# Moving sixteen key choices to later gathered rows in a layer with product-key retrieval

## The chip, the core and the metric

The kernel runs on one core of one Trainium2 chip. The metric is device time in microseconds (us) from one launch; the time of the kernel before is the median of three runs. The engines are TensorE (PE in the profile, its weight loads PEld), VectorE (DVE), ScalarE (ACT), GpSimd (POOL) and SyncE (SP, which only issues transfers here). A "q" behind an engine name means its sequencer.

## What is computed

One encoder layer on 512 tokens of width 1024. The first sub-layer (a gated MLP group and a retention group) gives `h`. The second, which matters here, is a product-key retrieval over 16384 single-neuron experts:

```
q = (h @ w_q) -> 8 heads x 2 halves x 128
scores = q . sub_keys                       # 128 keys a half
top_s, top_i = top_k(scores, 16)            # both halves
cand = top_s[0][:, None] + top_s[1][None]   # 16 x 16
best_s, best_pos = top_k(cand, 16)          # 16 experts a head and token
gates = softmax(best_s)
act = gelu(x . u_tab[experts]);  out = sum(gates * act * v_tab[experts])
```

Each token so picks 8 heads x 16 = 128 experts. Then comes a residual and a layer norm.

## The kernel before

**Two ways for the experts.** The 512 tokens are four tiles of 128. For two tiles (256 tokens, the gathered ones) the kernel fetches each token's expert rows by indirect transfers: 256 "rows" n = 0..255, each 128 tokens x 1024 numbers (0.5 MB) of `peer_u` and later the same of `peer_v`. For the other two tiles (the dense ones) TensorE multiplies with all experts, block after block, and a matrix of gates, zero where an expert wasn't chosen, weighs them.

**Choices.** Both kinds need the top 16 of every head. A *unit* is one head of one tile. There are 16 gathered units (`choose_gathered`, L1015) and 16 dense ones (`choose_dense`, L1030), all on VectorE. A dense choice takes two top-16 of 128 scores, the candidate sums (L963), a top-16 of 112 candidates, and ends with an increment of `s_chosen`. It begins with a wait for its key scores (`s_sc`, L1033), which ScalarE writes out (L694) after TensorE's `query` and `keys` jobs. After every fourth dense choice comes one lookup for four (`pruned_positions` and `look_up`, L981 to L1012).

**VectorE's order.** VectorE walks the rows in one loop (L1203). At row n it first makes the choices that `chosen_before(n)` (L47) lists, then `dense_offsets` at n = 54, `dense_gates` at n = 67, the gate round at n = 80, then `product_row(n)` (L1063, the dot product with a `u` row), and from n = 32 on `add_row(n - 32)` (L1084, which adds a weighted `v` row). Of one pass, the order is choices, product, add:

```python
        for n in range(ROWS + LAG):
            for c in chosen_before(n) if n < ROWS else ():
                ...
            if n == 54:
                dense_offsets()
            if n == 67:
                dense_gates()
            if n == ROUND_ROW:
                dve.wait_ge(s_selT, 2)
                ...
            if FIRST_ROWS <= n < ROWS:
                product_row(n)
            if n >= LAG:
                add_row(n - LAG)
```

`LAG` is 32. The gathered unit u is chosen at row 16(u - 2) + 2, so at rows 2, 18, 34, 50, 66, 82 and so on. Before the change the dense ones are chosen at rows 8, 11, 14, ..., 53.

**What an add needs.** The first add of a unit (n = 32 for unit 0, 48 for unit 1, 64 for unit 2, 80 for unit 3) waits in `weights` (L1067) for `s_gel`, the gelu of the unit's sixteen dot products, made by ScalarE (L624). ScalarE works through one list of jobs in order. In that list the gelu of unit 0 stands behind the dense activation job `(0, 2)`, that of unit 1 behind `(0, 9)`, of unit 2 behind `(0, 20)`, of unit 3 behind `(0, 28)` (L170). A dense activation job ("act", L1436) is 32 matmuls of TensorE on one pair of expert blocks (1 MB), and one gelu of ScalarE from PSUM (L704). There are 32 in the first pass. Pairs of blocks come by SyncE into a ring of four (`load_pair`, L487); they are refilled when TensorE has used them.

**What else waits for the choices.** Act job 24 writes over the scores, so ScalarE waits there for `s_chosen` = 16 (L701). Right behind it ScalarE's `gates` job waits for `s_off` of `dense_offsets` (L627). TensorE's `selT` jobs, behind act job 29, wait for `s_gates` of `dense_gates` (L1450); act jobs 30 and 31 stand behind them.

**The gate round.** At row 80 VectorE waits for `s_selT`, splits the gates (L1135), then for 32 groups writes one-hot rows (L1097 to L1104), of which TensorE makes gate tiles (L1462), and multiplies them into the activations (L1147). The first multiplication waits for TensorE, whose gate jobs stand behind act job 31, and for ScalarE's half of the one-hot rows (L607, L609). No row is processed in the round. Behind it TensorE's expert products start (L1301).

**Gathers.** GpSimd issues the gathers in order, `u` row n and `v` row n - 32 in turn, into rings of six rows each. A slot is free when VectorE has used row n - 6 (L556, L566).

Of the kernel before, what the change touches and what calls it, by code (L numbers as in the profile page):

```python
# [5 lines left out]
P = 128  # L6
# [5 lines left out]
PH, TOPK, NK = 8, 16, 128  # L12
# [4 lines left out]
GUNITS = GATHERED * PH  # L17
DENSE = (NT - GATHERED) * P
# [5 lines left out]
LAG = 2 * TOPK  # L24
ROUND_ROW = 80
FIRST_ROWS = 3
QUARTER = HALF // 2
TEAMS = DENSE // 16
SPREAD = ((1, 0), (1, 1))
# [17 lines left out]
def chosen_before(n):  # L47
    units = []
    if n % TOPK == 2 and n // TOPK + 2 < GUNITS:
        units.append(n // TOPK + 2)  # L50
    if n >= 8 and (n - 8) % 3 == 0 and (n - 8) // 3 < DENSE // P * PH:
        units.append(GUNITS + (n - 8) // 3)
    return units


# [20 lines left out]
def static_jobs():  # L76
# [6 lines left out]
    def add(kind, *arg, by):  # L83
        jobs.append((kind, arg, by))
# [107 lines left out]
    def dense_second_half(r, units):  # L192
# [4 lines left out]
        for n in range(HALF):  # L197
            if r == 0 and n >= QUARTER + 1 and (n - QUARTER) % 2:
                m = (n - QUARTER) // 2
                add("team", 1, 0, m, by="act")  # L200
# [40 lines left out]
def layer(nc, x, w_in, sgu_ln_w, sgu_ln_b, sgu_w_s, sgu_b, decay_fwd, decay_bwd, gn_w, w_out, ln1_w, ln1_b,  # L241
# [15 lines left out]
    with ctx:  # L257
# [321 lines left out]
        def _(act):  # L579
# [13 lines left out]
            for kind, arg, by, b, n in JOBS:  # L593
# [116 lines left out]
                elif kind == "team":  # L710
                    _, s, m = arg
                    if m == 0:
                        act.wait_ge(s_vblkd, QUARTER * (s + 1))
                    A.activation(X[:, QUARTER * s:QUARTER * (s + 1), 16 * m:16 * m + 16],
                                 bank.rearrange("p (t i) -> p i t", t=16), ACT.Copy,
# [36 lines left out]
        def _(dve):  # L752
# [184 lines left out]
            def first_norm(t, known=0):  # L937
                fence()
                layer_norm(xh[:, t * D:(t + 1) * D], lnp[:, 0, :], lnp[:, 1, :], s_h, known).then_inc(s_h, 1)
# [119 lines left out]
            def product_row(n):  # L1059

                u, e = divmod(n, TOPK)
                dve.wait_ge(s_u[n % RING], 16 * (1 + n // RING))
                V.tensor_tensor_reduce(out=urow[n % RING], in0=urow[n % RING],  # L1063
                                       in1=xh[:, u // PH * D:(u // PH + 1) * D], scale=1.0, scalar=0.0,
                                       op0=ALU.mult, op1=ALU.add, accum_out=dots[:, u % 4, e:e + 1]).then_inc(s_dot, 1)
# [45 lines left out]
            def team_rows_of(r, s, m):  # L1111

                g = TEAM0[r, s] + m
                keys = grid[:, r * HALF + s * QUARTER:r * HALF + (s + 1) * QUARTER, :]
                V.tensor_tensor(eq16, selT[:, 0, 16 * m:16 * m + 16].rearrange("p (q t) -> p q t", q=4).unsqueeze(
                    2).broadcast_to([P, 4, QUARTER, 4]), keys.unsqueeze(1).broadcast_to([P, 4, QUARTER, 4]),
                    ALU.is_equal)
# [32 lines left out]
            def gated_gelu(n):  # L1150

                b, _ = BANK["act", 1, n]
                if n % TEAMS == 0:
                    dve.wait_ge(s_gx, n // TEAMS + 1)
                dve.wait_ge(s_gl, n + 1)
                x3 = X[:, 2 * n:2 * n + 2, :]
                V.tensor_tensor(x3, ps[:, b, :].rearrange("p (i n) -> p i n", i=2), x3, ALU.mult).then_inc(free[b], 1)
# [38 lines left out]
            first_norm(2)  # L1196
            for n in range(FIRST_ROWS):
                product_row(n)
# [4 lines left out]
            for n in range(ROWS + LAG):  # L1203
                for c in chosen_before(n) if n < ROWS else ():
                    if c < GUNITS:
                        choose_gathered(c)
                    else:
                        choose_dense(c - GUNITS)
# [17 lines left out]
                for k in products_after(n):  # L1226
                    gated_gelu(k)
                if FIRST_ROWS <= n < ROWS:
                    product_row(n)
# [294 lines left out]
```

## Time and profile before

| what | value |
|---|---|
| median of three runs | 1511.4 us (1507.3 to 1514.91) |
| the profiled execution's own time | 1510.52 us |
| its span | 1508.6 us |
| PE busy | 1355.1 us (90%) |
| DVE busy | 1167.1 us (77%) |
| POOL busy | 663.3 us (44%) |
| ACT busy | 381.8 us (25%) |
| bytes moved | 444.25 MB, mean 294 GB/s |

The span is the time from the first to the last instruction. Times in rows are microseconds from its start. In a timeline row an entry in brackets is the idle time of the engine just before the instruction, and what ended it. "PEclk" in the windows is the granted TensorE clock as a share of 2.4 GHz.

### The profile page before, as it was taken

How to read it: one execution, taken by the hardware profiler on the slowest of the kernel's cores; microseconds unless marked ns; L12 is line 12 of the kernel's file. 1: busy time of each engine (PE TensorE's matmuls, PEld its weight loads, DVE VectorE, ACT ScalarE, POOL GpSimd, SP SyncE). 2: the span in 40 equal slices, each digit the busy share in tenths (PEclk: the TensorE clock that was granted, in tenths of full speed). 3: DMA queues.
4: the chain of work that ended last, by engine and by line, in shares of the span. 5: the costliest groups of instructions: out<-in, count | busy, mean ns of one | idle time of the engine just before them, and what ended most of it. 6: DMA issues, size and time to landing. Idle time of an engine off the chain costs nothing.

```text
span 1508.6 us, 18614 instructions
## 1 busy us (share of the span) xinstructions
PE 1355.1 (90%) x6418; PEld 948.9 (63%) x6418; DVE 1167.1 (77%) x2515; ACT 381.8 (25%) x769; POOL 663.3 (44%) x548
## 2 busy tenths in 40 slices
PE   8999989999999996776999799999799999999940
PEld 6787754788888885554444355588688864444410
DVE  5837347668888898769887899989888888666688
ACT  4233010211111011179210446556431110000010
POOL 2253101222443355600456465636365675666572
PEclk9999989999999997765999899999899999999975
DMA  7311524446888889920699998999799999999995
GB/s 238 138 57 56 185 65 142 143 164 202 322 338 346 333 326 382 408 104 1 239 414 414 390 398 348 411 346 394 251 384 383 414 413 414 413 414 413 413 349 211
DMA packets 118285, 444.25 MB, mean 294 GB/s; under 512 B 11568, under 2 KB 24368, under 8 KB 101808
## 3 DMA queue, kind: packets, MB, share of 16 engines
q0 software_dynamic: 73728, 268.47, 46.4%
q1 hardware_dynamic: 43888, 173.56, 29.7%
q8 instruction: 51, 0.84, 0.2%
q10 hardware_dynamic: 576, 1.05, 0.2%
q14 instruction: 42, 0.34, 0.1%
HBM read 440.93 MB, written 2.10 MB: 294 GB/s over the span
## 4 chain that ended last, share of the span: by engine, by line
PE 51%; DMA 15%; DVE 15%; issue 5%; POOL 5%; ACT 4%; DVEq 3%; ACTq 1%; SPq 0%
PE ps L1248 32%; DMA big<-in_peer_v_dram,idx 12%; PE ps L1265 6%; PE ps L1301 6%; DVE y L1084 4%; POOL big L567 3%; DMA big<-in_peer_u_dram,idx 3%; POOL big L557 2%; DVE big L1063 2%; ACT wr L607 2%; ACT wr L609 1%; PE ps L1475 1%; PE ps L1388 1%; ACTq L608 1%; PE ps L1407 1%
## 5 line engine op out<-in xcount | busy, mean ns | idle before, releaser
L557 POOL DMA_INDIRECT big<-in_peer_u_dram,idx x256 | 311.0, 1215 | 573.0 <-DVE dots L1063 475.2
L1084 DVE SCALAR_TENSOR_TENSOR y<-big,wgt,y 128x1024 f32<-128x1024 f32 x256 | 328.2, 1282 | 48.0 <-DMA big<-in_peer_v_dram,idx 34.5
L1063 DVE CUSTOM_DVE_ANT_0 big<-big,xh 128x1024 f32<-128x1024 f32 x256 | 311.6, 1223 | 61.8 <-DMA big<-in_peer_u_dram,idx 33.4
L567 POOL DMA_INDIRECT big<-in_peer_v_dram,idx x256 | 291.3, 1138 | 114.9 <-issue 69.6
L1248 PE MATMUL ps<-xT,big 128*128 128x256 f32 x1024 | 234.0, 387 | 16.6 <-issue 16.5
L1248 PEld LDWEIGHTS ps<-xT,big 128*128 128x128 f32 x1024 | 198.2, 194 | 48.0 <-issue 21.0
L1301 PE MATMUL ps<-big,pool_mem 128*128 128x512 f32 x512 | 226.3, 598 | 0.0
L1301 PEld LDWEIGHTS ps<-big,pool_mem 128*128 128x128 f32 x512 | 97.5, 192 | 119.8 <-issue 119.8
L1301 PE MATMUL ps<-y,pool_mem 128*128 128x512 f32 x256 | 116.1, 605 | 0.8 <-DVEq L1223 0.8
L1248 PE MATMUL ps<-xT,y 128*128 128x256 f32 x512 | 115.3, 384 | 0.0
L1248 PE MATMUL ps<-xT 128*128 128x256 f32 x512 | 114.4, 382 | 0.0
L1301 PE MATMUL ps<-xT,pool_mem 128*128 128x512 f32 x256 | 113.5, 593 | 0.0
L1248 PEld LDWEIGHTS ps<-xT,y 128*128 128x128 f32 x512 | 98.3, 193 | 13.5
L1248 PEld LDWEIGHTS ps<-xT 128*128 128x128 f32 x512 | 97.7, 192 | 13.3
L1248 PE MATMUL ps<-xT,pool_mem 128*128 128x256 f32 (+1 forms) x512 | 99.8, 353 | 1.8 <-ACTq L676 1.5
L1248 PEld LDWEIGHTS ps<-xT,pool_mem 128*128 128x128 f32 x512 | 86.1, 191 | 11.5 <-issue 2.4
L1301 PEld LDWEIGHTS ps<-y,pool_mem 128*128 128x128 f32 x256 | 49.3, 195 | 60.9 <-issue 59.8
L1301 PEld LDWEIGHTS ps<-xT,pool_mem 128*128 128x128 f32 x256 | 48.3, 190 | 59.3 <-issue 59.3
L435 POOL TENSOR_TENSOR weight_parts<-big,weight_parts 128x1024 fp32r<-128x1024 f32 x20 | 49.0, 2472 | 81.5 <-ACT weight_parts L583 81.4
L615 ACT ACTIVATE sel<-iota,gated 128x128 f16<-128x128 f32 x256 | 83.7, 552 | 0.1
L1265 PE MATMUL ps<-weight_parts,x_hi 128*128 128x512 f32 x320 | 81.9, 399 | 1.2 <-ACT weight_parts L583 1.2
L704 ACT ACTIVATE pool_mem<-ps 128x512 f32<-128x512 f32 x32 | 19.1, 597 | 219.4 <-PE ps L1248 147.9
(226 smaller groups left out, 1484.1 us busy)
## 6 DMA issues: line engine op xcount, KB each, us to landing
big<-u_pairs_dram SPq DMA_DIRECT2D x32, 1024.0 KB
big<-v_pairs_dram SPq DMA_DIRECT2D x32, 1024.0 KB
y<-u_pairs_dram SPq DMA_DIRECT2D x16, 1024.0 KB
xT<-u_pairs_dram SPq DMA_DIRECT2D x16, 1024.0 KB
y<-v_pairs_dram SPq DMA_DIRECT2D x16, 1024.0 KB
xT<-v_pairs_dram SPq DMA_DIRECT2D x16, 1024.0 KB
big<-in_w_in_dram SPq DMA_DIRECT2D x24, 512.0 KB, 5.6
pool_mem<-in_peer_w_q_dram SPq DMA_DIRECT2D x12, 1024.0 KB, 6.5
```

The source lines that it names most:

```text
L435: return engine.tensor_tensor(w_lo(g)[:, ks, :], w_full(g)[:, ks, :], w_hi(g)[:, ks, :].bitcast(f32), ALU.subtract)
L557: nc.gpsimd.indirect_dma_start(urow[n % RING], None, peer_u2, bass.IndirectOffsetOnAxis(ap=idx[:, u, e:e + 1], axis=0)).then_inc(s_u[n % R ...
L567: nc.gpsimd.indirect_dma_start(vrow[n % RING], None, peer_v2, bass.IndirectOffsetOnAxis(ap=idx[:, u, e:e + 1], axis=0)).then_inc(s_v[n % R ...
L607: A.activation(four[:, :, t], iota[:], ACT.Abs, bias=minus_key[:, c:c + 1])
L608: A.drain()
L615: A.activation(ohl[:, t // 4, :, t % 4], iota[:], ACT.Abs, bias=minus_key[:, c:c + 1])
L704: A.activation(X[:, i:i + 2, :], bank.rearrange("p (i n) -> p i n", i=2), ACT.Gelu).then_inc(free[b], 1)
L1063: V.tensor_tensor_reduce(out=urow[n % RING], in0=urow[n % RING], in1=xh[:, u // PH * D:(u // PH + 1) * D], scale=1.0, scalar=0.0, op0=ALU. ...
L1084: V.scalar_tensor_tensor(acc_rows[t], vrow[n % RING], wgt[:, u % 2, e:e + 1], acc_rows[t], ALU.mult, ALU.add).then_inc(s_vadd, 1)
L1248: last = T.matmul(dst, lhs(i), rhs(i), start=(i == 0), stop=(i == n - 1))
L1265: last = T.matmul(dst, *((a, b_) if x_left else (b_, a)), start=(n == 0 and k == 0), stop=(n == 2 and k == KC - 1))
L1301: last = T.matmul(acc[a][:, half * 512:(half + 1) * 512], X[:, i, a * P:(a + 1) * P], rows_v[:, half * 512:(half + 1) * 512], start=False, ...
```

## The change

The dense choices begin at row 24 in place of row 8, and come every second row in place of every third: rows 24, 26, ..., 54. Row 54 is that of `dense_offsets`, which stands behind the choices in the loop. Nothing else is touched.

```diff
+CHOICES_ROW = 24
...
-    if n >= 8 and (n - 8) % 3 == 0 and (n - 8) // 3 < DENSE // P * PH:
-        units.append(GUNITS + (n - 8) // 3)
+    if n >= CHOICES_ROW and (n - CHOICES_ROW) % 2 == 0 and (n - CHOICES_ROW) // 2 < DENSE // P * PH:
+        units.append(GUNITS + (n - CHOICES_ROW) // 2)
```

## Rows read from the trace of the kernel before

**Rows 1.** The windows view, engines' busy time by stretch (start:end, length, busy, ...).

```profile
core 0: us, PE busy (x) PEld busy (x) DVE busy (x) ACT busy (x) POOL busy (x), PEclk, DMA share, GB/s
...
419.40:550.00 130.60, 130.60 (x606) 114.95 (x605) 115.00 (x356) 17.71 (x29) 47.22 (x42) 1.00 0.88 332
550.00:584.00 34.00, 23.34 (x101) 19.19 (x99) 31.94 (x50) 1.19 (x2) 25.98 (x26) 0.84 0.98 381
...
655.60:720.80 65.20, 40.52 (x497) 30.97 (x494) 59.83 (x121) 62.77 (x157) 0.00 (x0) 0.50 0.01 4
```

**Rows 2.** VectorE's waits between 293 and 419.6 us (total, times, longest).

```profile
DVE top L943 <- ACTq L695: 17.9, 1, 17.9
```

**Rows 3.** Timeline of ScalarE: its part of act job 2, and the first gelu.

```profile
415.31 0.60 ACT L704 ACTIVATE pool_mem<-ps 128x512 f32<-128x512 f32 x1 [6.31 <-issue]
...
418.93 0.22 ACT L624 ACTIVATE dots<-dots 128x16 f32<-128x16 f32 x1
```

**Rows 4.** Timeline of VectorE at row 32: its weights, the first add, product 33.

```profile
419.18 0.23 DVE L1072 SCALAR_TENSOR_TENSOR wgt<-dots,rsum,best 128x16 f32<-128x16 f32 x1 [1.30 <-ACT dots L624]
419.50 1.28 DVE L1084 SCALAR_TENSOR_TENSOR y<-big,wgt,y 128x1024 f32<-128x1024 f32 x1
420.92 1.23 DVE L1063 CUSTOM_DVE_ANT_0 big<-big,xh 128x1024 f32<-128x1024 f32 x1
```

**Rows 5.** VectorE at the round: last add, splitting, second group, first and last multiplication, row 80.

```profile
630.76 1.28 DVE L1084 SCALAR_TENSOR_TENSOR y<-big,wgt,y 128x1024 f32<-128x1024 f32 x1
...
638.55 0.29 DVE L1135 CAST pieces<-work 128x256 f16<-128x256 f32 x1 [6.51 <-ACTq L723]
...
642.50 0.68 DVE L1104 TENSOR_TENSOR ohi<-work,pieces 128x1024 f16<-128x1024 f16 x1
...
655.60 0.69 DVE L1147 SCALAR_TENSOR_TENSOR pool_mem<-ps,pool_mem 128x512 f32<-128x512 f32 x1 [12.42 <-PE ps L1462]
...
719.98 0.69 DVE L1147 SCALAR_TENSOR_TENSOR pool_mem<-ps,pool_mem 128x512 f32<-128x512 f32 x1 [1.38 <-PE ps L1462]
720.85 1.23 DVE L1063 CUSTOM_DVE_ANT_0 big<-big,xh 128x1024 f32<-128x1024 f32 x1 [0.18 <-issue]
```

**Rows 6.** VectorE around one dense choice, and around a choice with its lookup.

```profile
447.75 1.28 DVE L1084 SCALAR_TENSOR_TENSOR y<-big,wgt,y 128x1024 f32<-128x1024 f32 x1
...
455.00 1.23 DVE L1063 CUSTOM_DVE_ANT_0 big<-big,xh 128x1024 f32<-128x1024 f32 x1 [0.20 <-issue]
...
461.28 1.28 DVE L1084 SCALAR_TENSOR_TENSOR y<-big,wgt,y 128x1024 f32<-128x1024 f32 x1
...
475.72 1.22 DVE L1063 CUSTOM_DVE_ANT_0 big<-big,xh 128x1024 f32<-128x1024 f32 x1
```

**Rows 7.** Timeline of VectorE: dense offsets and the end of the dense gates.

```profile
549.75 0.17 DVE L1043 COPY dsum<-gated 128x16 f32<-128x16 f32 x1
...
597.25 0.42 DVE L1056 TENSOR_TENSOR gated<-gated,dsum 128x256 f32<-128x256 f32 x1
```

**Rows 8.** Timeline of TensorE: the starts of act jobs 0 and 25, first and last selT transposes.

```profile
394.38 7.07 PE L1248 MATMUL ps<-xT,y 128*128 128x256 f32 x32
...
567.05 3.40 PE L1248 MATMUL ps<-xT,big 128*128 128x256 f32 x15
...
623.17 0.27 PE L1451 MATMUL ps<-ident,sel 128*128 128x128 f32 x1
...
628.86 0.37 PE L1453 MATMUL ps<-ident,gated 128*128 128x128 f32 x1 [0.96 <-issue]
```

**Rows 9.** The windows view of TensorE alone (length, busy, PEclk, DMA share, GB/s).

```profile
636.00:640.00 4.00, 3.88 (x9) 0.50 1.03 410
...
644.00:648.00 4.00, 4.00 (x20) 1.00 0.83 292
```

**Rows 10.** VectorE's waits between 419.4 and 632.1 us (total, times, longest).

```profile
DVE top L948 <- issue: 2.3, 1, 2.3
...
DVE y L1084 <- issue: 1.2, 1, 1.2
```

## The prediction

> **What bounds the kernel now.** I read the windows view by stretch first, then VectorE's waits ahead of the gate round, then the timelines of VectorE, ScalarE and TensorE at three points: the first wait for scores, the first add, the start of the round. Over the whole page TensorE is the busiest engine. The question here is narrower: what decides when the gate round starts, since the change touches only work ahead of it.
>
> The windows [rows 1] show three stretches. Up to 550 us TensorE is never without work. Then, with no dense choices left, every row brings two gathers, VectorE is nearly always busy (31.94 of 34.00 us) and TensorE isn't (23.34 of 34.00), with 381 GB/s moved: its block loads come late. In the round, 655.60 to 720.80 us, nearly nothing is moved (4 GB/s).
>
> Then two waits of VectorE. Ahead of row 8 it idles 17.9 us for key scores [rows 2]; this wait goes with the change. At row 32 it idles 1.30 us for the first gelu [rows 4]. ScalarE makes that gelu at 418.93 us, 3.6 us after it began its part of act job 2 at 415.31 us [rows 3]. Act job 2 is TensorE's, which started job 0 at 394.38 us and job 25 at 567.05 us [rows 8], that is one every 6.91 us, without a gap. So the first add can't come before 419.5 us, whatever VectorE does ahead of it.
>
> Last, the start of the round [rows 5]. The last add ends at 630.76 + 1.28 = 632.0 us. VectorE waits 6.51 us for `selT`, works on the first two groups until 643.2 us, and waits 12.42 us for TensorE's first gate tile. The first multiplication is at 655.60 us. **So VectorE has 6.51 + 12.42 = 18.9 us of slack at the round, and TensorE sets its start.** The change is measured against this slack.
>
> **The change, part by part.**
>
> *Removed: the wait at row 8.* VectorE goes on with rows 8 to 23, and the scores are long there at row 24. This puts it 17.9 us ahead, for the moment.
>
> *Moved across row 32.* Before, the choices at rows 8, 11, ..., 32 are nine, with two lookups, all ahead of the first add. After, rows 24, 26, 28, 30 and 32 are five, with one lookup. Four choices and one lookup pass from in front of the first add to behind it. From the start of one add to the product behind it is 420.92 - 419.50 = 1.42 us [rows 4]. With a dense choice between it is 455.00 - 447.75 = 7.25 us, so a choice costs 5.83 us; with a choice and a lookup 475.72 - 461.28 = 14.44 us, so a lookup costs 14.44 - 1.42 - 5.83 = 7.19 us [rows 6]. Together 4 x 5.83 + 7.19 = **30.5 us**.
>
> *Ahead of row 32* VectorE is then 17.9 + 30.5 = 48.4 us early, and would come to the first add at 419.5 - 48.4 = 371 us. Gathers may slow rows 8 to 23, since VectorE no longer gives the rings time to fill. If each took 1.42 + 1.23 = 2.65 us, the pace of a row with two gathers [rows 4], in place of 1.23 us, the 16 rows would cost 23 us more: 394 us. Both are ahead of 419 us. All the lead is lost at the wait for the gelu of unit 0, since that hangs on act job 2. I cost rows 8 to 31 at nothing: they are hidden under this wait of 25 to 48 us.
>
> *Behind row 32* VectorE has the same rows, adds and gathered choices as before, and 30.5 us more of dense choices. The gelu of unit 1 is made behind act job 9 and that of unit 2 behind act job 20, by 470 and 545 us at 6.91 us a job, before VectorE needs them. It so comes to row 80 at 632.0 + 30.5 = 662.5 us. Splitting and two groups take 643.2 - 638.55 = 4.6 us [rows 5] and a drain; the first multiplication is at about **667.2 us against 655.60 us, 30.5 - 18.9 = 11.6 us later.**
>
> *Who waits for the later choices.* `dense_offsets` moves from 549.75 to 580.3 us, the end of `dense_gates` from 597.67 to 628.2 us [rows 7]. ScalarE waits at act job 24 for `s_chosen`, then for `s_off` until 580.5 us. TensorE would end job 24 at 567.05 us [rows 8] and has four banks, 4 x 6.91 = 27.6 us of work: it isn't stopped there. It is stopped at `selT`, which it would reach at 567.05 + 5 x 6.91 = 601.6 us or somewhat later, until 628.2 us. The transposes take 628.86 + 0.37 - 623.17 = 6.1 us [rows 8], so act job 30 starts at 634.3 us. At full clock jobs 30 and 31 end at 648.1 us, ahead of VectorE. The blocks are in by then. What TensorE lost to late blocks before, it loses to a wait, and neither decides.
>
> *The clock.* TensorE stands idle before those two jobs. The trace shows a granted clock of 0.50 (1.2 GHz) from 636 to 640 us, after little work, and 1.00 (2.4 GHz) from 644 us [rows 9]. If both jobs ran at 1.2 GHz throughout, they would take 27.6 us and end at 661.9 us. ScalarE's gelu is 0.60 us [rows 3], its part of a group and TensorE's gate tile at most the round's pace, (719.98 - 655.60) / 31 = 2.08 us each [rows 5]: 666.7 us, still ahead of 667.2 us. So I cost the clock at nothing, by a thin margin. The Trainium skill (TensorE: Matmul & The Clock Gate, "What's actually happening") says that half rate is the default and activity releases it; by that alone the two jobs lie between the cases just worked out. The trace agrees, with its 0.50 and then 1.00.
>
> *The round and after.* The same 32 multiplications follow, VectorE and ScalarE both nearly full [rows 1], so row 80 moves from 720.85 to 732.5 us. During the round the rings stand full: GpSimd issues no gather (0.00, x0) and 4 GB/s are moved [rows 1]. The kernel leaves the round in the same state as before, only later; nothing behind it can have been done ahead. **The 11.6 us go through to the end.** The profiled execution's own 1510.52 us become 1522.1 us. It lies 0.9 us under the median of the runs, so against the median I say 1511.4 + 11.6 = **1523.0 us**.
>
> *Bounds.* Below: VectorE idles 2.3 and 1.2 us in the stretch behind row 32 for what the profile calls issue [rows 10]. With TensorE stopped at `selT` there is less traffic, and both might go: +8.1 us. Above: the cold clock's thin margin and a few more such waits, some 5 us: +17 us. The two ends are rare cases of the trace and the price of a choice is steady, so I take the middle.
>
> **The rivals.**
>
> *Faster.* The mechanism is traffic: late blocks cost TensorE its time behind 550 us, and the change lets sixteen rows of gathers go early. TensorE only gains for the round if VectorE isn't last there. That decides at the first add: the extra 30.5 us fit the slack of 18.9 us only if the add could start 11.6 us earlier, at 408 us. Unstarved TensorE would have its 32 jobs done at 394.4 + 32 x 6.91 = 615.5 us, and `selT` at 622 us. The first multiplication could then be up to 30 us earlier; with VectorE's own work in the way, half of it is likelier: 1511.4 - 15 = 1496 us. For it: the 17.9 us wait, and TensorE's idle time at 98% DMA share [rows 1]. Against it: the first gelu at 418.93 us [rows 3]. The Trainium skill (Perfetto Trace Analysis, "Optimization Strategy") tells one to find the gaps and make what they wait for start sooner or finish faster; taken at the gap ahead of row 8 alone, it speaks for this rival. Chance 0.05.
>
> *No change.* VectorE's lateness is hidden under TensorE. This decides at the slack: the moved work would have to cost under 18.9 + 7.6 = 26.5 us against 30.5 us worked out, or 27.0 us with the idle time of [rows 10] won back. Some may also be won back behind the round, where VectorE isn't always last. It would give 1512 to 1519 us, say 1516 us. The Trainium skill (Perfetto Trace Analysis, "Identifying the Most-Contended Engine") would judge by occupancy and put TensorE, 90% busy, first; by that a later VectorE costs nothing. TensorE's gaps behind 550 us speak against it [rows 1]. Chance 0.15.
>
> *More than forecast.* TensorE or ScalarE becomes the last at the round on top, by the cold clock or by the gelu of unit 3 (ScalarE waits there for row 63, 30.5 us later than before). It would give 1526 to 1530 us and lies in the forecast's upper bound.
>
> **How the numbers follow.** 0.5% (7.6 us) is about what a measurement of this kernel can tell from no change. Slower by more has 0.80: the forecast of 1523 us with its bounds. Within it has 0.15, faster 0.05. The range for 8 in 10 leaves out the faster rival and the lower half of "no change": from 1511.4 + 4 = 1515.5 us to 1511.4 + 17 = 1528.5 us.
>
> **What the changed kernel's profile would show.** No wait for scores ahead of the first dense choice. At row 32 a wait of VectorE for ScalarE's gelu of 25 to 48 us, ended at 419 us still. `dense_offsets` near 580 us. TensorE with a gap of some 20 us ahead of `selT`. At row 80 no wait for `selT` and hardly one for the first gate tile; the first multiplication near 667 us, row 80 near 732 us, and the same distance from there to the end, 1508.6 - 720.85 = 787.8 us. The prediction is wrong if the wait at row 32 is short, if the first multiplication isn't later than 656 us, or if that last distance changes by more than a few us.

## The result: 1523.4 us, 0.86% slower

The changed kernel takes 1523.44 us (median of 10 runs, 1518.98 to 1527.52), the kernel before 1511.07 us (10 runs beside them). The ratio is 1.0086, with a 95% interval of 1.0066 to 1.0106. The profiled execution took 1525.7 us, with a span of 1523.8 us. The forecast was 1523.0 us.

### The profile after

Line numbers are one higher than before. First the windows view (start:end, length, busy of each engine, PEclk, DMA share, GB/s), for the stretches that answer to [rows 1]: VectorE's choices and rows behind the first add, the rows without choices in two parts, and the round.

```profile
core 0: us, PE busy (x) PEld busy (x) DVE busy (x) ACT busy (x) POOL busy (x), PEclk, DMA share, GB/s
312.00:419.40 107.40, 105.58 (x595) 94.00 (x594) 57.22 (x217) 18.86 (x33) 27.89 (x24) 1.00 0.66 235
422.20:583.50 161.30, 161.30 (x749) 142.00 (x748) 140.78 (x476) 20.78 (x33) 49.20 (x43) 1.00 0.79 290
...
604.00:630.00 26.00, 4.79 (x11) 1.65 (x9) 21.82 (x58) 0.81 (x2) 12.03 (x12) 0.62 0.95 380
630.00:672.80 42.80, 17.97 (x91) 15.46 (x92) 36.03 (x51) 5.61 (x15) 26.84 (x27) 0.70 0.97 374
672.80:738.00 65.20, 40.53 (x496) 30.98 (x493) 59.79 (x122) 62.78 (x156) 0.00 (x0) 0.50 0.04 14
```

Ahead of 419 us VectorE works only 57.22 of 107.40 us. Between 604 and 672.8 us TensorE is idle for two thirds of the time (4.79 of 26.00 us and 17.97 of 42.80 us busy) and VectorE is not. The round itself is as long as before: 65.20 us.

VectorE's timeline at row 32 (answers to [rows 4]):

```profile
375.58 1.23 DVE L1064 CUSTOM_DVE_ANT_0 big<-big,xh 128x1024 f32<-128x1024 f32 x1 [0.20 <-issue]
...
420.42 0.17 DVE L1070 RECIPROCAL rsum<-esum 128x1 f32<-128x1 f32 x1 [43.60 <-ACT best L588]
421.88 0.23 DVE L1073 SCALAR_TENSOR_TENSOR wgt<-dots,rsum,best 128x16 f32<-128x16 f32 x1 [1.30 <-ACT dots L625]
422.20 1.28 DVE L1085 SCALAR_TENSOR_TENSOR y<-big,wgt,y 128x1024 f32<-128x1024 f32 x1
```

Row 32's product is made at 375.58 us, and its add waits until 422.20 us: first 43.60 us for ScalarE's exponential, which stands just ahead of the gelu in the same job, then 1.30 us for the gelu. The 17.9 us of [rows 2] are gone, and 44.9 us have come.

VectorE's timeline at `dense_offsets`, `dense_gates` and the round (answers to [rows 5, 7]):

```profile
582.91 0.17 DVE L1044 COPY dsum<-gated 128x16 f32<-128x16 f32 x1
...
629.83 0.43 DVE L1057 TENSOR_TENSOR gated<-gated,dsum 128x256 f32<-128x256 f32 x1
...
662.07 1.28 DVE L1085 SCALAR_TENSOR_TENSOR y<-big,wgt,y 128x1024 f32<-128x1024 f32 x1
663.44 0.30 DVE L1136 CAST pieces<-work 128x256 f16<-128x256 f32 x1
...
667.39 0.69 DVE L1105 TENSOR_TENSOR ohi<-work,pieces 128x1024 f16<-128x1024 f16 x1
672.75 0.69 DVE L1148 SCALAR_TENSOR_TENSOR pool_mem<-ps,pool_mem 128x512 f32<-128x512 f32 x1 [4.67 <-PE ps L1463]
...
737.12 0.69 DVE L1148 SCALAR_TENSOR_TENSOR pool_mem<-ps,pool_mem 128x512 f32<-128x512 f32 x1 [1.36 <-PE ps L1463]
737.99 1.22 DVE L1064 CUSTOM_DVE_ANT_0 big<-big,xh 128x1024 f32<-128x1024 f32 x1 [0.18 <-issue]
```

VectorE goes from its last add into the round without a wait. But it still waits 4.67 us for the first gate tile. The timelines of TensorE and ScalarE show why:

```profile
604.29 2.31 PE L1450 MATMUL ps<-xh,ohi 128*128 128x512 f32 x5
607.67 0.59 PE L1450 MATMUL ps<-xh,ohi 128*128 128x512 f32 x1 [1.08 <-issue]
609.77 0.59 PE L1450 MATMUL ps<-xh,ohi 128*128 128x512 f32 x1 [1.51 <-issue]
612.57 1.01 PE L1450 MATMUL ps<-xh,ohi 128*128 128x512 f32 x1 [2.21 <-issue]
630.31 0.47 PE L1452 MATMUL ps<-ident,sel 128*128 128x128 f32 x1 [16.73 <-DVE gated L1057]
...
639.79 7.07 PE L1249 MATMUL ps<-xT 128*128 128x256 f32 x32
```

```profile
640.00 0.60 ACT L705 ACTIVATE pool_mem<-ps 128x512 f32<-128x512 f32 x1 [7.00 <-issue]
669.12 0.60 ACT L705 ACTIVATE pool_mem<-ps 128x512 f32<-128x512 f32 x1 [28.53 <-remote]
```

TensorE waits 16.73 us for the dense gates, as foreseen. Its last act job ends at 639.79 + 7.07 = 646.9 us. But ScalarE's part of that job comes only at 669.12 us, when the gathers have ended, and the profile puts the 28.53 us down to "remote", a releaser that is none of the core's engines. I call this a *stop*. The changed kernel has a second, of 11.81 us, ended at 619.86 us. The kernel before has two of them in that view, 46.3 us together; there they show in TensorE as matmuls of one job coming singly, some 2 us apart, with "issue" between them. I had taken that for late blocks. Both stops of the kernel before in ScalarE's timeline, and in GpSimd's the gathers around the pause in which the first of them ends:

```profile
586.81 0.60 ACT L704 ACTIVATE pool_mem<-ps 128x512 f32<-128x512 f32 x1 [25.87 <-remote]
...
636.78 0.60 ACT L704 ACTIVATE pool_mem<-ps 128x512 f32<-128x512 f32 x1 [20.41 <-remote]
```

```profile
582.67 0.94 POOL L567 DMA_INDIRECT big<-in_peer_v_dram,idx  x1 [0.31 <-issue]
595.11 1.74 POOL L557 DMA_INDIRECT big<-in_peer_u_dram,idx  x1 [11.50 <-DVE dots L1063]
```

The end of a stop goes with the start of a pause of the gathers. GpSimd's row of gathers ends at 582.67 + 0.94 = 583.6 us, because VectorE makes the gathered choice of row 66 and frees no slot, and the stop ends at 586.81 us. The second ends at 636.78 us, 2.7 us behind the last gather ahead of the round. Of the 29 "remote" waits that the fourteen profiles show from 419 us to the round, 25 end within 4.1 us of the start of such a pause (over 3 us without a gather). So TensorE's lateness at the round isn't quite independent of VectorE: in most profiles a stop that is under way there ends only when VectorE has come to the round and the gathers have run out. That the pause ends the stop isn't shown; the two only go together.

### The profile page after: what moved, and what is told of

Its sections match the earlier page's. It is cut to its first block, busy times and chain, and to the rows that moved or that the text cites. A ratio compares the mean times of both kernels' runs of the same rounds, so it can differ in the third digit from the quotient of the medians.

```text
span 1523.8 us, 18614 instructions
## 1 busy us (share of the span) xinstructions
PE 1352.5 (89%) x6418; PEld 949.9 (62%) x6418; DVE 1167.6 (77%) x2515; ACT 381.8 (25%) x769; POOL 661.3 (43%) x548
## 4 chain that ended last, share of the span: by engine, by line
PE 41%; DVE 23%; DMA 12%; issue 6%; POOL 5%; ACT 4%; DVEq 4%; another core or an unknown queue 2%; ACTq 1%; SPq 0%
PE ps L1302 15%; PE ps L1249 13%; DMA big<-in_peer_v_dram,idx 9%; PE ps L1266 7%; DVE y L1085 6%; DVE big L1064 4%; POOL big L568 3%; DMA big<-in_peer_u_dram,idx 3%; ACT wr L608 2%; POOL big L558 2%; PE ps L1476 1%; ACT wr L610 1%; PE ps L1408 1%; DVE work L947 1%
## 5 line engine op out<-in xcount | busy, mean ns | idle before, releaser
L1249 PE MATMUL ps<-xT,big 128*128 128x256 f32 x1024 | 226.4, 381 | 0.0
L1249 PEld LDWEIGHTS ps<-xT,big 128*128 128x128 f32 x1024 | 194.9, 191 | 26.4
L1302 PE MATMUL ps<-xT,pool_mem 128*128 128x512 f32 x256 | 118.0, 608 | 5.7 <-issue 5.7
L1463 PE MATMUL ps<-ohi,wr 128*128 128x64 f16 x512 | 41.9, 241 | 48.4 <-ACT wr L610 21.8
```

Of the source, the lines that this page charges most:

```text
L1249: last = T.matmul(dst, lhs(i), rhs(i), start=(i == 0), stop=(i == n - 1))
L1302: last = T.matmul(acc[a][:, half * 512:(half + 1) * 512], X[:, i, a * P:(a + 1) * P], rows_v[:, half * 512:(half + 1) * 512], start=False, ...
L1463: last = T.matmul(bank[:, t * HALF:(t + 1) * HALF], ohj[:, n_ % 2, t // 4, :, t % 4], ohi[:, n_ % 2, t // 4, c, :, t % 4], start=(c == 0), ...
```

## The experiments

Twelve kernels ran. The last column but one is the start of the first multiplication of the round in each profile, the last one what remains from there to the end of the span.

| run | choices at rows | what else | median us | ratio to before (95%) | first multiplication | rest |
|---|---|---|---|---|---|---|
| before | 8, 11, ..., 53 | | 1511.07 | 1 | 655.6 | 853.0 |
| changed | 24, 26, ..., 54 | | 1523.44 | 1.0086 (1.0066 to 1.0106) | 672.8 | 851.0 |
| e1 | 24, 26, ..., 54 | first gelu early | 1510.77 | 1.0005 (0.9991 to 1.0019) | 657.1 | 853.1 |
| e2 | 8, 11, ..., 53 | first gelu early | 1512.52 | 1.0014 (0.9998 to 1.0029) | 658.6 | 849.3 |
| e3 | 8, 10, ..., 38 | | 1535.09 | 1.0169 (1.0147 to 1.0192) | 681.2 | 847.7 |
| e4 | 20, 22, ..., 50 | | 1517.0 | 1.0046 (1.0029 to 1.0063) | 667.3 | 847.6 |
| e5 | 24, 26, ..., 54 | gathers of 64 partitions | 1524.2 | 1.0079 (1.0061 to 1.0098) | 670.5 | 849.4 |
| e6 | 8, 11, ..., 53 | gathers of 64 partitions | 1514.08 | 1.0015 (0.9999 to 1.0031) | 661.8 | 850.1 |
| e7 | 24, 27, ..., 69 | three gelus early | 1480.75 | 0.9801 (0.9782 to 0.982) | 626.8 | 851.3 |
| e8 | 24, 27, ..., 69 | | 1539.34 | 1.0181 (1.0162 to 1.0201) | 685.7 | 849.2 |
| e9 | 8, 11, ..., 53 | gathers of half rows | 1511.84 | 1.0008 (0.999 to 1.0025) | 656.4 | 849.2 |
| e10 | 24, 26, ..., 54 | first gelu 3 jobs later | 1544.23 | 1.0216 (1.0197 to 1.0235) | 690.8 | 851.4 |
| e11 | 8, 11, ..., 53 | first gelu 3 jobs later | 1515.47 | 1.0036 (1.002 to 1.0053) | 660.7 | 849.4 |
| e12 | 24, 26, ..., 54 | gathers of half rows | 1522.15 | 1.0073 (1.0047 to 1.0098) | 667.8 | 851.0 |

Each ratio is to runs of the kernel before made beside that group: their medians are 1511.07 us for the changed kernel, 1509.94 us for e1 to e4, 1511.46 us for e5 to e8, and 1510.04 us for e9 to e12.

The last column is the first finding. While the start of the round moves over 64 us, the rest keeps within 847.6 to 853.1 us. **Whatever the change does, it does through the start of the round**, to within these 5.5 us.

### e1 and e2: the first gelu early

```diff
     for n in range(PH):
...
         if n:
             add("keys", n - 1, 1, by="act")
+        if n == 4:
+            jobs.append(("gelu", (0,), None))
...
-    during = {(0, 2): 0, (0, 9): 1, (0, 20): 2, ...
+    during = {(0, 9): 1, (0, 20): 2, ...
```

e1 is the changed kernel with this edit, e2 the kernel before with it.

> The changed kernel, with the gelu of unit 0 taken from behind act job 2 and put among ScalarE's query jobs, behind the fourth head's key scores (near 360 us). My theory (the cost is the wait at row 32, since the first add is pinned to act job 2, and four choices and a lookup now stand behind it): VectorE's wait of 43.6 + 1.3 us at row 32 goes, the first add comes near 380 us in place of 422 us, VectorE is at row 80 near 621 us, TensorE or ScalarE sets the start of the round, and the kernel is no slower than the one before: 1495 to 1512 us. Rival A (the closer spacing of the choices or the earlier gathers cost the time): it stays near 1523 us. Rival B (ScalarE's late part of act job 31 costs the time): it stays above 1515 us.

> The kernel before, with the same move of unit 0's gelu and the dense choices at rows 8, 11, ..., 53. Control for the run before it. My theory: VectorE wins only its 1.30 us at row 32, and has slack at the round anyway, so the time stays within 3 us of the kernel before (1508 to 1514 us). If the early gelu were worth something by itself (fewer table loads between TensorE's jobs), it would be 5 us or more faster.

The first add of e1 comes at 375.36 us, and the cost of the change is gone: ratio 1.0005. The old rows gain nothing by the same edit (1.0014). VectorE's waits in e1, from row 8 to the round, are now those of an engine with time on its hands:

```profile
DVE pieces L1138 <- ACTq L726: 19.6, 1, 19.6
DVE pool_mem L1150 <- PE ps L1465: 11.9, 1, 11.9
```

So the choices' new rows and the gathers that go early cost no time once the first add is free. Nor do they gain any: TensorE's stops stay, 52.6 us in two. What cost was the wait at row 32, because four choices and a lookup had moved behind it.

### e10 and e11: the first gelu late

```diff
-    during = {(0, 2): 0, ...
+    during = {(0, 5): 0, ...
```

> The changed kernel with the gelu of unit 0 three act jobs later, behind job 5 in place of job 2. Theory (the first add is pinned to that gelu, and VectorE is last at the round): every us of it shows, 3 x 6.91 = 20.7 us less what VectorE's present 4.67 us wait for the first gate tile gives back: 16 to 21 us above the changed kernel, 1539 to 1545 us. Rival (VectorE is not what sets the round's start): under 8 us.

> The kernel before with the same late gelu, which makes VectorE wait some 21 us more at row 32. Theory: VectorE has 18.9 us of slack at the round, so 20.7 us cost only 0 to 6 us: 1511 to 1517 us. Rival (there is no such slack): 15 us or more above the kernel before.

e10's median is 1544.23 - 1523.44 = 20.8 us above the changed kernel's. In the profiles the first multiplication moves by less, 690.8 - 672.8 = 18.0 us, since the wait for the first gate tile shrinks from 4.67 to 1.25 us. Nearly all of the 20.7 us show either way. e11 is 5.4 us above the runs of before beside it (1510.04 us). VectorE's waits in e11:

```profile
DVE rsum L1069 <- ACT best L587: 21.1, 1, 21.1
...
DVE pool_mem L1147 <- PE ps L1462: 4.8, 1, 4.8
```

It waits 21.1 us more at row 32 and only 4.8 us are left of the 18.9 us at the round. These 4.8 us are the same wait as the 4.67 us of the changed kernel: a stop of 26.3 us ends at 657.08 us, behind the last gather, and VectorE would have been ready at 660.72 - 4.76 = 655.96 us, close to the old 655.60 us. The old kernel has the slack that the prediction gave it, the new one hardly any. This pair is the cleanest evidence for the sum.

### e3 and e4: the start of the choices

> The changed kernel with the choices beginning at row 8 again, but still every second row (8, 10, ..., 38). Thirteen choices then stand ahead of the first add in place of nine. My theory (only what is left behind the pinned first add counts, and VectorE's total without a wait at row 32 is what it was before): VectorE reaches the first add about 30 us later, near 450 us, but row 80 at about 631 us as before; same time as the kernel before, within 3 us. Rival A (the closer spacing costs): slower by 5 us or more.

> The changed kernel with the choices beginning at row 20 (20, 22, ..., 50). Seven choices and one lookup ahead of the first add in place of nine and two. My theory: 2 x 5.83 + 7.19 = 18.9 us pass behind the first add, just the slack of 18.9 us at the round, so the time is 0 to 5 us above the kernel before (1511 to 1516 us), and well under 1523 us. Rival (it is the start behind the scores' wait or the free rows 8 to 23 that costs, by earlier gathers): nearly the full cost, 1520 us or more.

Only `CHOICES_ROW` differs from the changed kernel, 8 in e3 and 20 in e4. e3 missed its expectation by far: 25 us slower than before, not equal. The first add came at 449.56 us, as expected near 450 us, but VectorE came to row 80 some 12 us late: it waits 12.2 us in `dense_gates` for ScalarE's exponential, which stands behind act job 24 and so behind two stops. Then it waits 20.4 us more for `selT` and 11.9 us for the first gate tile, so TensorE sets the start. What had changed were the stops. Here are ScalarE's waits put down to "remote", in e3:

```profile
ACT pool_mem L705 <- remote: 81.3, 3, 28.3
```

And one of the three in TensorE's timeline, within a single act job:

```profile
513.33 4.48 PE L1249 MATMUL ps<-xT,big 128*128 128x256 f32 x20
518.08 0.38 PE L1249 MATMUL ps<-xT,big 128*128 128x256 f32 x1 [0.26 <-issue]
518.80 0.38 PE L1249 MATMUL ps<-xT,big 128*128 128x256 f32 x1 [0.35 <-issue]
520.91 0.58 PE L1249 MATMUL ps<-xT,big 128*128 128x256 f32 x1 [1.73 <-issue]
523.00 0.59 PE L1249 MATMUL ps<-xT,big 128*128 128x256 f32 x1 [1.51 <-issue]
...
533.53 10.07 PE L1249 MATMUL ps<-xT,big 128*128 128x256 f32 x36 [1.52 <-issue]
```

Twenty matmuls run at full pace, then for 15 us one every 2 us or so, then the rest at full pace. A job waits for its pair of blocks ahead of its first matmul, and for the same pair once more ahead of its seventeenth. A stop behind the twentieth matmul of a job is so no late block. With the last choice at row 38, the stretch without dense choices is 42 rows long in place of 27, and holds three stops in place of two. The round starts 681.2 - 655.6 = 25.6 us later, about the size of one stop. That the longer stretch makes the third stop is argued from this one run.

e4 came out 7.1 us above the runs of before beside it (1509.94 us), a little over its range of 0 to 5 us. VectorE is at its first gate tile at 652.03 + 1.28 + 4.8 = 658.1 us and waits 9.24 us, so here the stops set the start and not VectorE. By itself VectorE would be 658.1 - 655.6 = 2.5 us late: the dose of 18.9 us was nearly covered, as worked out. The rest comes from a stop of 24.6 us that ended at 659.18 us, in the middle of act job 31.

### e5, e6, e9 and e12: less traffic

```diff
-                nc.gpsimd.indirect_dma_start(urow[n % RING], None, peer_u2,
-                                             bass.IndirectOffsetOnAxis(ap=idx[:, u, e:e + 1], axis=0)
+                m = P // 2 if 54 <= n < 86 else P
+                nc.gpsimd.indirect_dma_start(urow[n % RING][0:m, :], None, peer_u2,
+                                             bass.IndirectOffsetOnAxis(ap=idx[0:m, u, e:e + 1], axis=0)
```

That is e5 (new rows) and e6 (old rows), with the same for `v` rows 22 to 53. In e9 (old rows) and e12 (new rows) the gathers keep all partitions and fetch 512 numbers in place of 1024. All four kernels leave out half the data of these rows and compute with old data in its place; they are for timing only.

> The changed kernel, but the gathers issued at rows 54 to 85 fetch 64 of 128 partitions (u rows 54 to 85, v rows 22 to 53), so half the traffic in the stretch without choices; the other partitions of those rows compute with old data. In the changed kernel's trace ScalarE's part of act job 31 came at 669.12 us, 22 us after TensorE's matmuls of that job, and the first gate tile so 4.67 us late. Theory: such stops of TensorE and ScalarE (one of some 20 to 28 us each, two before the round in both kernels) come with full transfer engines. Then they go; but VectorE is last at the round, so the first multiplication comes only 4 to 6 us earlier (near 667 us) and the time is 1515 to 1520 us. Rival (the stops have to do with the order of jobs, not with traffic): they stay, and so does 1523 us.

> The kernel before with the same halved gathers. Theory: here TensorE and ScalarE are last at the round, through two stops of some 20 us each, so without full transfer engines the round starts when VectorE comes to it: first multiplication near 637 us in place of 655.6 us, and the time is 14 to 20 us lower, 1491 to 1498 us. Rival (late block loads or the stops are not what sets the round's start): within 4 us of the kernel before.

> The kernel before, but the gathers issued at rows 54 to 85 fetch half rows (512 of 1024 numbers, from wrong places; the other half of each row computes with old data), on all 128 partitions. The run with 64 partitions left the transfer engines' busy share at 0.95 to 1.02 in the stretch ahead of the round and so did not take the load away. Theory (TensorE's stops come with full transfer engines, and they set the round's start): here the share falls to 0.7 to 0.85, the stops of 20 to 25 us go, the first multiplication comes near 637 us and the time is 10 to 20 us under the kernel before (1491 to 1501 us). Rival: stops and time stay within 4 us though the share falls.

> The changed kernel with the same short rows. Theory: VectorE is last at the round here, so only the 4.67 us wait for the first gate tile goes, and the time is 1515 to 1521 us: 3 to 8 us under the changed kernel, and some 20 us above the kernel before with short rows. Rival (the changed kernel is slow by transfers): it gains as much as the kernel before does, and the distance between the two stays 12 us.

My theory of the stops fell: e5, e6 and e9 all missed their expected times, and e12 came 1.2 us above its range. Gathers of half the partitions left the share of e6 at 0.95 to 1.02 while they moved 222 to 253 GB/s, so that run told little. The half rows of e9 did bring the share down, as its windows show:

```profile
550.00:584.00 34.00, 24.69 (x106) 20.00 (x104) 31.91 (x47) 1.19 (x2) 26.38 (x26) 0.86 0.79 265
584.00:612.00 28.00, 25.53 (x107) 21.75 (x108) 23.82 (x55) 5.37 (x7) 12.93 (x12) 0.87 0.74 249
612.00:632.00 20.00, 12.59 (x40) 7.60 (x38) 18.45 (x24) 3.78 (x6) 15.39 (x16) 0.75 0.83 273
```

But the two stops stayed (43.3 us against 46.3 us), and so did the time (1.0008). So the stops need neither full transfer engines nor the full bytes. GpSimd's column is unchanged beside [rows 1]: 26.38 of 34 us against 25.98, the same number of gathers one behind the other. In e12 the stops did shrink (24.0 us in two, against 40.3 us in the changed kernel) and the wait for the first gate tile fell from 4.67 to 1.2 us, so an influence of the traffic isn't ruled out. The profiled execution was 5.0 us shorter than that of the changed kernel, but the ratio hardly moved (1.0073 against 1.0086).

### e7 and e8: choices almost up to the round

```diff
-    if n >= CHOICES_ROW and (n - CHOICES_ROW) % 2 == 0 and ...
+    if n >= CHOICES_ROW and (n - CHOICES_ROW) % 3 == 0 and ...
...
-    during = {(0, 2): 0, (0, 9): 1, (0, 20): 2, ...
+    during = {(0, 2): 1, (0, 12): 2, ...
...
-                if n == 54:
+                if n == 70:
                     dense_offsets()
-                if n == 67:
+                if n == 74:
                     dense_gates()
```

e7 has all of it, with the gelu of unit 0 behind the third head's key scores. e8 leaves the gelus where they were.

> A candidate to beat both: dense choices at rows 24, 27, ..., 69 (every third again), dense offsets at row 70 and dense gates at row 74, with the gelus of units 0, 1 and 2 moved ahead in ScalarE's list (behind the third head's key scores, act job 2 and act job 12). Theory: the choices now thin out the gathers almost up to the round, so transfer engines aren't full and at most one of the two stops of TensorE stays; VectorE does not wait at row 32 and is at row 80 near 615 to 620 us; first multiplication near 625 to 640 us in place of 655.6 us, time 1482 to 1500 us. Rival (the stops stay wherever the choices are): no faster than 1508 us.

> The same rows (24, 27, ..., 69; offsets at 70, gates at 74) with the gelus where they were. Only three choices then stand ahead of the pinned first add in place of nine, and no lookup in place of two. Theory: six choices and two lookups, 6 x 5.83 + 2 x 7.19 = 49.4 us, pass behind the first add, 30 us more than the slack of 18.9 us, and ScalarE waits at act job 24 for the last choice near 645 us; time 1535 to 1555 us. Rival (thinner gathers repay it): under 1525 us.

e7 beats both kernels: ratio 0.9801 (0.9782 to 0.982), 30.7 us under the runs of before beside it and 1.3 us under its expected range. Its first multiplication is at 626.80 us. Timeline of VectorE and windows of the same run:

```profile
612.78 1.28 DVE L1087 SCALAR_TENSOR_TENSOR y<-big,wgt,y 128x1024 f32<-128x1024 f32 x1
614.15 0.29 DVE L1138 CAST pieces<-work 128x256 f16<-128x256 f32 x1
...
626.80 0.69 DVE L1150 SCALAR_TENSOR_TENSOR pool_mem<-ps,pool_mem 128x512 f32<-128x512 f32 x1 [8.01 <-PE ps L1465]
```

```profile
550.00:584.00 34.00, 34.00 (x159) 29.94 (x158) 29.45 (x106) 3.07 (x4) 6.77 (x7) 1.00 0.80 297
584.00:612.00 28.00, 28.00 (x126) 23.17 (x125) 26.45 (x37) 9.17 (x17) 19.80 (x19) 1.00 0.94 364
```

TensorE is never without work up to 612 us, where from 550 to 584 us it had 23.34 of 34.00 us before, and one stop of 9.1 us is left of two with 46.3 us. Neither part gives this alone: the early gelu of unit 0 gives 1.0014 or 1.0005, the spread rows 1.0181. The early gelus of units 1 and 2 were not tried by themselves. In e8 VectorE waits 61.8 + 1.3 us at row 32, and TensorE waits up to 52.9 us for ScalarE, which waits for the last choice.

## Why the prediction was right

- **The pinned first add** held. It came at 422.20 us with the lead of VectorE lost at it, after 44.9 us of waiting (25 to 48 forecast). e1 and e10 move the gelu and the time follows.
- **The lead ahead of row 32**: row 32's product at 375.58 us, between the 371 and 394 us worked out. The waits for gathered rows were 6.2 us in all.
- **The price of 30.5 us** was a little high. From the first add to the end of the last it took 663.35 - 422.20 = 241.15 us, against 632.04 - 419.50 = 212.54 us: 28.6 us more. Less idling for "issue" (5.2 us against 5.9 us, the longest 1.4 us) is 0.7 us of the difference; the rest is open.
- **The slack of 18.9 us** held, by e11.
- **The first multiplication** came at 672.75 us and not at 667.2 us: 5.6 us off. 2.7 us were there from the start: TensorE's query matmuls that stand at 294.95 us before stand at 297.65 us after, and VectorE reaches row 8 only at 295 us, so the changed rows had no part in most of it. In e1 and e3, which have the new spacing too, they stand at 296.4 us. The price gave back 1.9 us. The rest is the 4.67 us wait for the first gate tile. There the step "at full clock jobs 30 and 31 end at 648.1 us, ahead of VectorE" was right for TensorE's matmuls (646.9 us) and missed ScalarE's stop until 669.12 us. That it came so near is partly luck too: the 6.1 us given to the transposes was read inside a stop, and from the first transpose to act job 30 it now took 631.64 - 630.31 = 1.3 us, while the gates ended at 630.3 us and not at 628.2 us.
- **A pure shift behind the round** held, in all fourteen profiles. The rest of the changed kernel was 2.0 us shorter than before, within the 5.5 us over which it varies among them.
- **The median moved less than the profile**: 12.4 us against 15.2 us of span. The profiled execution was in the upper half of its runs. That the median met the forecast within 0.4 us is partly luck: against the profile the forecast was 3.6 us low (1522.1 against 1525.7 us), and in the sum a price 1.9 us high stands against a wait not foreseen.
- **"Its block loads come late"** was wrong. TensorE's lost time behind 550 us is two stops in the middle of its work (seen mid-job in e3), which stay with half the gathered bytes and without full transfer engines (e9). It did not touch the sum, since that took the old start of the round as measured. But it carried into the faster rival, which put its hope in traffic. e1 meets that rival's condition, with the first add at 375.36 us and the early gathers in place, and gains nothing, since the stops stay. Its size was about right: in e7, with the first add free and the stops mostly gone, the round starts 28.8 us earlier (up to 30 us were worked out), but it is the spread choices that bring this.
- **The other rivals.** "No change" by occupancy failed: TensorE's matmuls are the busiest row of the page, 89% of the span (its weight loads are 62%, VectorE 77%), and a later VectorE still cost its full excess over the slack. The cold clock didn't matter: job 30 took 8.32 us, and job 31 ran its 32 matmuls in 7.07 us, at full pace.

What stays open is what a stop is. It falls into the stretches where each row brings two gathers with no choice between them, it holds back TensorE's matmuls and the signal of the job before for up to 29 us, it mostly ends close to the start of a pause of the gathers, and fewer and shorter ones are left with choices between the rows (e7). TensorE's instructions arriving late would look alike: the view of transfers lists 51 of an "instruction" kind on one queue in the kernel before. VectorE's 2.3 us of "issue" [rows 10] also end with the first stop, at 586.70 us. No run tests that. Whether a stop goes with the number of gathers that GpSimd issues in a row, which e5, e6, e9 and e12 all left as it was, wasn't tried.

## What to carry to other kernels

Work moved later past a wait on another engine isn't free because it removes an earlier wait: find the next point that is pinned by the other engine's order, count what passes behind it, and compare that with the slack at the next meeting point. Here, moving the pin (the gelu of unit 0 in ScalarE's list) took the whole cost away, and only a moved pin together with moved work gave 2%. And when an engine stutters, look whether it stops ahead of a job or in the middle of one before blaming its loads.

## What the runs showed of the hardware

- Stops of up to 29 us in which TensorE issues a matmul every 2 us or so, or none, and ScalarE's and SyncE's waits for the job before end late: two in the kernel before (46.3 us), three in e3 (81.3 us), one of 9.1 us in e7.
- 25 of the 29 such waits of ScalarE end within 4.1 us of the start of a pause in GpSimd's gathers, as at 586.81 us in the kernel before, behind a last gather that ended at 583.6 us.
- Gathers of 64 partitions in place of 128 left the transfer engines' busy share at 0.95 to 1.02 at 222 to 253 GB/s, where whole gathers moved 381 GB/s at 0.98 [rows 1]. Gathers of half rows on all partitions brought it down to 0.74 to 0.83, at 249 to 273 GB/s. Here half the partitions meant fewer bytes, but not a lower busy share.
